# A hybrid encoder block on eight cores: attention turned by DMA, table products and two table copies moved to VectorE

## The chip, the cores and the metric

The kernel runs on the 8 cores of one Trainium2 chip. Each core computes one batch element from start to end, and the cores do not talk to each other. The metric is the device time of the slowest core, in microseconds (us).

## What is computed

One encoder layer over x of shape (8, 4096, 1024) in float32. Two branches share one normalised input: attention in a band of 128 positions to either side (8 query heads, 2 key/value heads, a learned sink), and a bidirectional state-space layer (S5, 32 groups of 16 channels, 64 complex states per group). They are gated, added, projected and followed by a gated feed-forward layer.

```
h = rmsnorm(x, norm1_g)
q, k, v, u, g_attn, g_ssm = split(h @ w_in)
attn = windowed_gqa(partial_rope(q), partial_rope(k), v, sink)      # |i-j| <= 128
ssm  = bidirectional_s5(u, lambda, dt, b, c, d, w_glu)
x = x + (sigmoid(g_attn) * (attn @ w_attn_branch) + sigmoid(g_ssm) * (ssm @ w_ssm_branch)) @ w_out
h2 = rmsnorm(x, norm2_g)
x = x + (silu(h2 @ w_ffn_gate) * (h2 @ w_ffn_up)) @ w_ffn_down
y = rmsnorm(x, norm_f_g)
```

## The kernel before

Every engine has a hand-written program, and each runs its instructions strictly in the written order; semaphores join them. The program has five stages, one after the other: projection (`pe_proj` and its partners), attention (`pe_attn`, `act_attn`, `dve_attn`, and the loop over b in `pool_program` and `sp_program`), scan, merge and feed-forward. The change touches the attention stage, and the loads at the start of the scan stage.

**Attention.** The loop runs over 64 iterations `it`, two per tile of 128 positions: n = it // 2 is the tile, kvh = it % 2 the key/value head. For each, TensorE makes up to three score tiles of 128 x 512 (`scores`), ScalarE takes their exponential into SBUF (`probs`), TensorE multiplies by the values into a PSUM bank that has two buffers (`out`), and VectorE takes the reciprocal of the row sums (`recip`) and scales the result into the bf16 tile `ao` (`norm`). `out(it)` waits for `norm(it - 2)`. When both heads of a tile are done, TensorE turns `ao` by four transposes into PSUM bank 5 (`ao_tr`), and VectorE copies the turned tile to `attnT` (`attnT_evac`).

**The tables.** Between these, the same loop builds the tables of the state-space layer: four iterations make one block b of two groups, 16 blocks in all. Each block has four table parts p, numbered n = 4b + p. A part is a sum of two products of 512 float32 elements per partition. GpSimd computes the first product into `pa2` (only for p < 3; `product` on VectorE does it for p = 3) and the second into `pb2`; VectorE adds them (`total`) and raises `tab_done`. Two buffers of each product let GpSimd start part n as soon as `total(n - 2)` is done. From the parts TensorE makes six output tables per block (`wt(b, e)`, e = 0 to 5, two PSUM banks in turn), which ScalarE copies to the SBUF tile `stage` (`w_evac`, counted by `wev_done`), and short convolution kernels (`kw`), which VectorE copies out (`k_evac`). VectorE works two parts ahead: in iteration `it` it makes part it + 2.

**SyncE** issues the stores per block: one of `stage` (`store_tab`, 1 MB) and nine small ones (`store_k`, runs of 32 bytes in DRAM). `total` of p = 2 may overwrite `stage` only when the store of two blocks earlier has landed (`tab_out`). After block 9 SyncE also loads two 1 MB tiles of h for the gates (`load_h`). GpSimd loads gate weights at b = 13.

**After attention** TensorE runs the first gate matmuls (`pe_gate`), then the scan stage, which reads the tables back (`load_tab`: per group one table load and two loads of the short kernels) in `S(g)` and `O(g)`.

In the trace the VectorE operations `total`, `product` and `norm` have one line, 1261, and are told apart by their shapes: 128x512 to bf16 is a `total`, 128x512 to f32 a `product`, 128x256 from PSUM a `norm`. `recip` is line 1267, `k_evac` lines 1305 and 1308, `attnT_evac` line 1314. GpSimd's first product is line 1537, its second 1538. ScalarE's exponential is line 878, its copies of the output tables lines 887 (e < 4) and 890 (e = 4, 5).

Of the kernel before, what the change touches and what calls it, by code (L numbers as in the profile page):

```python
# [37 lines left out]
def build():  # L38
# [26 lines left out]
    kp_d = nc.dram_tensor("kps", [32, 16, 31, 16], BF16, kind="Internal").ap()  # L65
# [5 lines left out]
    with st:  # L71
# [104 lines left out]
        ao = [view(R4 + 6144 + i * 1024, [512]) for i in range(2)]  # L176
# [22 lines left out]
        pa2 = [view(o, [2, 16, 16], F32) for o in (R4 + 28928, R2 + 50432)]  # L199
        pb2 = [view(R4 + 30976 + i * 2048, [2, 16, 16], F32) for i in range(2)]  # L200
        Kst = [view(R4 + 35072 + i * 256, [2, 2, 2, 16]) for i in range(2)]
        L0 = [view(R4 + 35584 + i * 64, [2, 16]) for i in range(2)]
# [7 lines left out]
        tabr = [view(R4 + i * 5120, [2560]) for i in range(4)]  # L210
# [45 lines left out]
        c_in, cb_in, c2_in, cb2_in = sem("c_in"), sem("cb_in"), sem("c2_in"), sem("cb2_in")  # L256
# [13 lines left out]
        rc_done, attn_done, aotr_done, attnT_done = sem("rc_done"), sem("attn_done"), sem("aotr_done"), sem("attnT_done")  # L270
# [3 lines left out]
        pa_done, pd_done, pb_done, tab_done = sem("pa_done"), sem("pd_done"), sem("pb_done"), sem("tab_done")  # L274
        wt_done, wev_done, kw_done, kev_done = sem("wt_done"), sem("wev_done"), sem("kw_done"), sem("kev_done")
# [5 lines left out]
        tb_in = [sem("tb_in%d" % k) for k in range(4)]  # L281
# [20 lines left out]
        sqn_done, rmn_done, rsn_done, xnn_done, nh_set = sem("sqn_done"), sem("rmn_done"), sem("rsn_done"), sem("xnn_done"), sem("nh_set")  # L302
# [43 lines left out]
        def store_k(eng, b, done):  # L346
            eng.wait_ge(kev_done, b + 1)
            for d in range(2):
                for kt in range(2):
                    i0 = 8 * kt + (15 if d == 0 else 0)  # L350
                    lo, hi = (1, 8) if (d, kt) == (0, 0) else ((0, 7) if (d, kt) == (1, 1) else (0, 8))
                    for gi in range(2):
                        dst = kp_d[2 * b + gi, :, i0 + lo:i0 + hi, :].rearrange("h l k -> l h k")
                        eng.dma_start(out=dst, in_=Kst[b % 2][lo * 16:hi * 16, d, kt, gi]).then_inc(done, 16)
            eng.dma_start(out=kp_d[2 * b:2 * b + 2, :, 15, :].rearrange("g h k -> h g k"), in_=L0[b % 2][0:16]).then_inc(done, 16)

# [6 lines left out]
        for _it, (_n, _k) in enumerate(its):  # L363
            for _d in taps(_n):
                score_no[_it, _d] = len(score_no)

# [1519 lines left out]
```

## Time and profile before

| | |
|---|---|
| median of 3 runs | 1887.74 us (1887.57 to 1896.11) |
| the profiled execution | 1886.36 us, span of its slowest core 1885.3 us |
| spans of the eight cores | 1876.3 to 1885.3 us, granted clock 0.991 to 0.994 |
| TensorE busy, whole span | 1795.9 us (95%) |
| VectorE, ScalarE, GpSimd busy | 844.6, 675.1, 449.9 us |
| projection stage | up to about 217 us |
| attention stage | about 217 to 388 us |
| scan, then merge | 413 to about 700, then to about 966 us |
| feed-forward | from about 981 us to the end |

The page's shares run over stages with different limits: the feed-forward stage is nearly half of the span and is TensorE alone, so the 95% say little about attention. What the change is worth has to be read between 217 and 388 us. In the rows below, "busy" counts overlapping instructions once; VectorE's next instruction usually begins up to 0.08 us before the one in front of it has ended. An idle time in square brackets stands with what ended it.

### The profile page before, as it was taken

What the parts mean: (1) busy time and instruction counts of PE and PEld (TensorE: products, weight loads), DVE (VectorE), ACT (ScalarE), POOL (GpSimd) and SP (SyncE); (2) the same over time, 40 slices, a digit from 0 to 9 for tenths busy, and PEclk for the clock granted to TensorE, in tenths of its full rate; (3) what the DMA queues carried; (4) which work ended last, traced back from release to release, by engine and by line L of the source; (5) the groups of instructions that cost most, each with busy time, mean ns of one, the idle gap of its engine ahead of it and who ended that gap; (6) DMA issues with size and microseconds to landing.
All of it is one profiled execution on the core that took longest, in us unless ns stands there. A gap on an engine that the chain in (4) does not pass through costs nothing.

```text
span 1885.3 us, 30747 instructions; the slowest of 8 cores (1876.3 to 1885.3 us)
## 1 busy us (share of the span) xinstructions
PE 1795.9 (95%) x10120; PEld 903.0 (48%) x10120; DVE 844.6 (45%) x1415; ACT 675.1 (36%) x1252; POOL 449.9 (24%) x465
## 2 busy tenths in 40 slices
PE   6989798799999999999999999999999999999998
PEld 3656455445555544444444444444444444444443
DVE  4887588646666625555632222322222222232222
ACT  3654498777777761101012121221212112121111
POOL 2000488645455523333430000000000000000000
PEclk9999899899999999999999999999999999999999
DMA  9533433674454459989899130212213022130201
GB/s 239 179 102 90 97 116 116 150 184 148 153 170 151 141 153 264 252 245 274 238 178 174 51 106 29 85 50 79 73 40 101 23 88 69 45 98 27 78 1 56
DMA packets 128796, 231.62 MB, mean 123 GB/s; under 512 B 51976, under 2 KB 87364, under 8 KB 121924
## 3 DMA queue, kind: packets, MB, share of 16 engines
q1 hardware_dynamic: 90724, 160.94, 27.4%
q0 software_dynamic: 24768, 28.88, 10.6%
q10 hardware_dynamic: 13152, 39.85, 5.7%
q8 instruction: 87, 1.43, 0.3%
q14 instruction: 65, 0.53, 0.1%
HBM read 174.59 MB, written 76.01 MB: 133 GB/s over the span
## 4 chain that ended last, share of the span: by engine, by line
PE 83%; DVE 4%; issue 4%; ACT 3%; DMA 3%; POOL 2%; SPq 0%; ACTq 0%; DVEq 0%; POOLq 0%
PE psum L787 16%; PE psum L770 16%; PE psum L775 16%; PE psum L596 11%; PE psum L707 6%; PE psum L721 6%; PE psum L436 2%; PE psum L476 2%; PE psum L693 2%; PE psum L613 1%; PE psum L479 1%; PE psum L408 1%; ACT arena L320 1%; PE psum L497 1%; DMA tabs<-arena 1%
## 5 line engine op out<-in xcount | busy, mean ns | idle before, releaser
L770 PE MATMUL psum<-arena 128*128 128x512 bf16 x1408 | 332.6, 379 | 1.8 <-DVE arena L1436 1.3
L775 PE MATMUL psum<-arena 128*128 128x512 bf16 x1408 | 332.6, 379 | 0.0
L1477 DVE TENSOR_TENSOR arena<-psum,arena 128x512 bf16<-128x512 f32 x176 | 121.8, 692 | 429.8 <-PE psum L775 418.5
L787 PE MATMUL psum<-arena 128*128 128x512 bf16 x1408 | 305.2, 379 | 0.0
L1029 ACT ACTIVATE arena<-psum 128x512 f32<-128x512 f32 x176 | 104.7, 596 | 439.2 <-PE psum L770 439.2
L596 PE MATMUL psum<-arena 128*128 128x512 bf16 x1024 | 232.8, 380 | 11.3 <-ACT arena L937 11.0
L770 PEld LDWEIGHTS psum<-arena 128*128 128x128 bf16 x1408 | 137.7, 98 | 168.3 <-issue 2.7
L775 PEld LDWEIGHTS psum<-arena 128*128 128x128 bf16 x1408 | 137.8, 98 | 166.1
L787 PEld LDWEIGHTS psum<-arena 128*128 128x128 bf16 x1408 | 137.8, 98 | 166.1
L1592 POOL TENSOR_SCALAR arena<-arena 128x1 f32<-128x1 f32 x64 | 12.2, 190 | 851.9 <-ACT arena L1037 517.7
L596 PEld LDWEIGHTS psum<-arena 128*128 128x128 bf16 x1024 | 99.4, 98 | 120.4 <-issue 14.0
L1037 ACT ACTIVATE arena<-arena 128x1024 bf16<-128x1024 f32 x32 | 33.8, 1057 | 291.7 <-DVE arena L1487 291.7
L1487 DVE TENSOR_TENSOR arena<-psum,arena 128x512 f32<-128x512 f32 x64 | 44.3, 692 | 169.2 <-PE psum L787 169.1
L1610 POOL TENSOR_TENSOR arena<-arena 128x512 bf16<-128x512 f32 x64 | 82.7, 1292 | 151.5 <-DVE arena L1421 151.3
L707 PE MATMUL psum<-arena 128*128 128x512 bf16 x512 | 112.5, 379 | 1.8 <-DVE arena L1411 1.8
L721 PE MATMUL psum<-arena 128*128 128x512 bf16 x512 | 112.0, 379 | 1.7 <-POOL arena L1610 1.7
L878 ACT ACTIVATE arena<-psum 128x512 bf16<-128x512 f32 x188 | 100.3, 640 | 19.4 <-PE psum L479 19.4
L408 PE MATMUL psum<-arena 128*128 128x512 bf16 x256 | 90.0, 396 | 7.4 <-DMA arena<-w_in 7.0
L1421 DVE TENSOR_TENSOR arena<-psum,arena 128x512 f32<-128x512 f32 x128 | 87.4, 690 | 21.1 <-PE psum L707 20.1
L1261 DVE TENSOR_TENSOR arena<-arena 128x512 bf16<-128x512 f32 (+1 forms) x80 | 88.9, 1111 | 17.9 <-DMA tabs<-arena 8.7
L937 ACT ACTIVATE arena<-psum 128x512 f32<-128x512 f32 x128 | 75.9, 594 | 41.4 <-PE psum L596 34.3
L1538 POOL TENSOR_TENSOR arena<-arena 128x512 f32<-128x512 f32 x64 | 87.2, 1371 | 2.2 <-DVE arena L1261 2.2
(150 smaller groups left out, 2212.6 us busy)
## 6 DMA issues: line engine op xcount, KB each, us to landing
arena<-x SPq DMA_DIRECT2D x64, 512.0 KB, 6.6
arena<-x2s SPq DMA_DIRECT2D x64, 512.0 KB, 4.3
tabs<-arena SPq DMA_DIRECT2D x16, 1024.0 KB, 4.3
arena<-tabs SPq DMA_DIRECT2D x32, 512.0 KB
sgs<-arena ACTq DMA_DIRECT2D x16, 1024.0 KB, 6.6
arena<-sgs SPq DMA_DIRECT2D x16, 1024.0 KB, 11.7
x2s<-arena ACTq DMA_DIRECT2D x32, 512.0 KB, 8.7
y<-arena SPq DMA_DIRECT2D x32, 512.0 KB, 2.6
```

The lines of the kernel that those rows point to most:

```text
L408: PE.matmul(pq, lhsT=lhs, rhs=wA[:, k, 0:512].rearrange("p (a j d) -> p j a d", a=2, j=4), start=k == 0, stop=k == 7)
L596: ins = PE.matmul(gate_bank(q), lhsT=wgc[m // 4][:, k, (m % 4) * 128:(m % 4 + 1) * 128], rhs=hTg[n % 2][:, k, :], start=k == 0, stop=k == 7)
L707: ins = PE.matmul(bank((6, 7, 0, 1)[q % 4]), lhsT=wbr[:, ki, mo * 128:(mo + 1) * 128], rhs=src[:, ki, cs], start=ki == 0, stop=ki == 3)
L721: ins = PE.matmul(bank(4 + half), lhsT=mgT[:, k, sub * 128:(sub + 1) * 128], rhs=wout[:, k, half * 512:(half + 1) * 512], start=k == 0, st ...
L770: ins = PE.matmul(bank(mo % 2), lhsT=wfg[mo // 4][:, k, ms], rhs=hh[:, k, :], start=k == 0, stop=k == 7)
L775: ins = PE.matmul(bank(2 + mo % 2), lhsT=wfu[mo // 4][:, k, ms], rhs=hh[:, k, :], start=k == 0, stop=k == 7)
L787: ins = PE.matmul(bank(4 + half), lhsT=aT[:, mo, sub * 128:(sub + 1) * 128], rhs=wfd[mo // 4][:, mo % 4, half * 512:(half + 1) * 512], sta ...
L878: A.activation(out=Pt[it % 2][d + 1], in_=bank(q % 3), func=AF.Exp, scale=0.125).then_inc(P_done, 1)
L1029: A.activation(out=sgf[mo % 2], in_=bank(mo % 2), func=AF.Silu).then_inc(sgf_done, 1)
L1261: return DV.tensor_tensor(out=out, in0=in0, in1=in1, op=op)
L1421: DV.tensor_tensor(out=t12[q % 4], in0=bank((6, 7, 0, 1)[q % 4]), in1=sgi[n % 2][br][:, mo, :], op=ALU.mult).then_inc(t12_done, 1)
L1477: DV.tensor_tensor(out=aT[:, mo, :], in0=bank(2 + mo % 2), in1=sgf[mo % 2], op=ALU.mult).then_inc(aT_done, 1)
```

## The change

- **Turned by DMA.** TensorE's transposes `ao_tr` and VectorE's copy `attnT_evac` are gone. SyncE issues one DMA transpose per tile (`turn_ao`), from SBUF to SBUF, ahead of `store_tab` in its queue. `ao` has four buffers instead of two; `norm` of head 0 waits for the transpose of four tiles earlier.
- **First product by VectorE.** GpSimd computes only the second product. VectorE computes the first of all four parts, into PSUM bank 5, which has become free, in one buffer; `total` reads it from there.
- **Two evacuations.** The output tables e = 4 and 5 of each block are copied by VectorE (`w_evac` in `dve_attn`) and no longer by ScalarE.
- **Short kernels.** `store_k` issues four DMAs per block instead of nine, with runs of 64 bytes. They are loaded per pair of groups (`load_kp`), by two DMAs in place of four, and TensorE reads them with a stride. SyncE's first loads for the scan are put in another order.
- Some semaphores are merged (`cb2_in` into `c2_in`, `nh_set` into `gz_done`).

The core of the diff:

```
-        ao = [view(R4 + 6144 + i * 1024, [512]) for i in range(2)]
+        ao = [view(R4 + 6144 + i * 1024, [512]) for i in range(2)] + [view(XS_OFF + 16384 + i * 1024, [512]) for i in range(2)]
...
@@ store_k
-                    lo, hi = (1, 8) if (d, kt) == (0, 0) else ((0, 7) if (d, kt) == (1, 1) else (0, 8))
-                    for gi in range(2):
-                        dst = kp_d[2 * b + gi, :, i0 + lo:i0 + hi, :].rearrange("h l k -> l h k")
-                        eng.dma_start(out=dst, in_=Kst[b % 2][lo * 16:hi * 16, d, kt, gi]).then_inc(done, 16)
-            eng.dma_start(out=kp_d[2 * b:2 * b + 2, :, 15, :].rearrange("g h k -> h g k"), in_=L0[b % 2][0:16]).then_inc(done, 16)
+                    i0, w = 8 * kt + (15 if d == 0 else 0), 7 if (d, kt) == (1, 1) else 8
+                    eng.dma_start(out=kp_d[b, :, i0:i0 + w].rearrange("h l g k -> l h (g k)"),
+                                  in_=Kst[b % 2][0:w * 16, d, kt].rearrange("p g k -> p (g k)")).then_inc(done, 16)
...
@@ pe_attn
-                if it >= 2 and it % 2 == 0:
-                    ao_tr(it // 2 - 1)
...
@@ O(g)
+                PE.wait_ge(kb_in[g // 2 % 2], 32 * (g // 4 + 1))
-                        PE.matmul(o, lhsT=X[:, kt, g, cs], rhs=T[:, 2048 + kt * 256:2304 + kt * 256], start=kt == 0, stop=False)
+                        PE.matmul(o, lhsT=X[:, kt, g, cs], rhs=kpr[g // 2 % 2][:, kt, :, g % 2, :], start=kt == 0, stop=False)
...
@@ act_attn
-                if o == 0 and b >= 1:
-                    w_evac(b - 1, 4)
-                    w_evac(b - 1, 5)
...
@@ dve_attn
-                if n >= 2 and kvh == 0:
-                    DV.wait_ge(aotr_done, n - 1)
+                if n >= 4 and kvh == 0:
+                    DV.wait_ge(aoT_in[n % 2], 16 * ((n - 4) // 2 + 1))
...
+            pa = bank(5).rearrange("p (g s h) -> p g s h", g=2, s=16)
+
+            def product(n):
+                ka, ca, _, _, _ = table_part(n // 4, n % 4)
+                if n >= 1:
+                    DV.wait_ge(tab_done, n)
+                tt(pa, ka, ca, ALU.mult).then_inc(pa_done, 1)
...
-                tt(dst.rearrange("p g (s h) -> p g s h", s=16), pa2[n % 2], pb2[n % 2], ALU.add).then_inc(tab_done, 1)
+                tt(dst.rearrange("p g (s h) -> p g s h", s=16), pa, pb2[n % 2], ALU.add).then_inc(tab_done, 1)
...
+            def w_evac(b, e):
+                DV.wait_ge(wt_done, 6 * b + e + 1)
+                c0 = 1536 + (e - 4) * 256
+                DV.tensor_copy(out=stage[b % 2][:, :, c0:c0 + 256], in_=bank(6 + e % 2).rearrange("p (g c) -> p g c", g=2)).then_inc(wevd_done, 1)
...
             for it in range(len(its)):
-                if it >= 3 and it % 2 == 1:
-                    attnT_evac((it - 3) // 2)
-                if it + 2 < len(its) and it % 4 == 1:
-                    product((it + 2) // 4)
+                if it + 2 < len(its):
+                    product(it + 2)
                 recip(it)
                 if it + 2 < len(its):
                     total((it + 2) // 4, (it + 2) % 4)
                 norm(it)
+                if it >= 4 and it % 4 == 0:
+                    w_evac(it // 4 - 1, 4)
+                    w_evac(it // 4 - 1, 5)
                 if it >= 4 and it % 4 == 1:
                     k_evac(it // 4 - 1, it)
...
@@ pool_program
-                    if p < 3:
-                        PL.tensor_tensor(out=pa2[n % 2], in0=ka, in1=ca, op=ALU.mult).then_inc(pa_done, 1)
                     PL.tensor_tensor(out=pb2[n % 2], in0=kb_, in1=cb, op=ALU.mult).then_inc(pb_done, 1)
...
@@ sp_program
+            def turn_ao(n):
+                SP.wait_ge(attn_done, 2 * n + 2)
+                SP.wait_ge(score_done, scores_through(min(2 * n + 3, 63)))
+                if n >= 2:
+                    SP.wait_ge(aoT_in[n % 2], 16 * (n // 2))
+                SP.dma_start_transpose(out=attnT[:, :, n * 128:(n + 1) * 128], in_=ao[n % 4]).then_inc(aoT_in[n % 2], 16)
...
             for b in range(16):
+                turn_ao(2 * b)
+                turn_ao(2 * b + 1)
                 store_tab(b)
```

VectorE before, twelve rows in the middle of the attention loop, from the `total` of part p = 2 to the copy of a turned tile in the next block. The row to bf16 of 128x2x256 or 128x512 that waits for `pb_done` is a `total`, the one that waits for `tab_done` alone a `product`, and those from PSUM of 128x256 are `norm`.

```order
L1261 TENSOR_TENSOR arena<-arena 128x2x256 [waits pa_done,pb_done,tab_done,tab_out1]
L1261 TENSOR_TENSOR arena<-psum,arena 128x256 [waits rc_done,aotr_done]
L1314 COPY arena<-psum 128x4x128 [waits aotr_done]
L1261 TENSOR_TENSOR arena<-arena 128x512 [waits tab_done]
L1267 RECIPROCAL arena<-psum 128x4 [waits pv_done,attn_done]
L1261 TENSOR_TENSOR arena<-arena 128x2x256 [waits pd_done,pb_done,tab_done]
L1261 TENSOR_TENSOR arena<-psum,arena 128x256 [waits rc_done]
L1305 CAST arena<-psum 128x128 [waits kw_done,kp_out0]
L1308 SCALAR_TENSOR_TENSOR arena<-arena,psum 16x16 x2
L1267 RECIPROCAL arena<-psum 128x4 [waits pv_done,attn_done]
L1261 TENSOR_TENSOR arena<-arena 128x512 [waits pa_done,pb_done,tab_done,wt_done,kw_done]
L1261 TENSOR_TENSOR arena<-psum,arena 128x256 [waits rc_done,aotr_done]
```

VectorE in the changed kernel, from the same `total` of the same block on; products are the rows into psum, and line 1282 is the copy of the output tables.

```order
L1242 TENSOR_TENSOR arena<-psum,arena 128x2x256 [waits pa_done,pb_done,tab_out1]
L1242 TENSOR_TENSOR arena<-psum,arena 128x256 [waits rc_done,aoT_in0]
L1282 CAST arena<-psum 128x2x256 [waits wt_done] x2
L1242 TENSOR_TENSOR psum<-arena 128x512 [waits tab_done]
L1248 RECIPROCAL arena<-psum 128x4 [waits pv_done,attn_done]
L1242 TENSOR_TENSOR arena<-psum,arena 128x2x256 [waits pa_done,pb_done]
L1242 TENSOR_TENSOR arena<-psum,arena 128x256 [waits rc_done]
L1289 CAST arena<-psum 128x128 [waits kw_done,kp_out0]
L1293 SCALAR_TENSOR_TENSOR arena<-arena,psum 16x16 [waits kev_done]
L1293 SCALAR_TENSOR_TENSOR arena<-arena,psum 16x16
L1242 TENSOR_TENSOR psum<-arena 128x512 [waits tab_done]
L1248 RECIPROCAL arena<-psum 128x4 [waits pv_done,attn_done]
```

A product now stands ahead of every `recip`, each `total` waits for the product just before it (`pa_done`), two copies have come in after the first `norm` of a block, and the copies of the turned tiles are gone.

SyncE before, one block: the table store and the nine short stores.

```order
L1686 DMA tabs<-arena 128x4096 [waits tab_done,wev_done]
L354 DMA kps<-arena 7x16x16 [waits kev_done]
L354 DMA kps<-arena 7x16x16
L354 DMA kps<-arena 8x16x16 x4
L354 DMA kps<-arena 7x16x16 x2
L355 DMA kps<-arena 16x2x16
```

SyncE in the changed kernel, one block.

```order
L1690 DMA_TRANSPOSE arena<-arena 128x4x128 [waits attn_done,score_done,aoT_in0]
L1690 DMA_TRANSPOSE arena<-arena 128x4x128 [waits attn_done,score_done,aoT_in1]
L1669 DMA tabs<-arena 128x4096 [waits tab_done,wev_done,wevd_done]
L350 DMA kps<-arena 8x16x32 [waits kev_done]
L350 DMA kps<-arena 8x16x32 x2
L350 DMA kps<-arena 7x16x32
```

Two transposes stand ahead of each table store, and four short stores behind it.

## Rows read from the trace of the kernel before

**Rows 1.** Windows: stretch, length, busy us per engine (instructions), TensorE clock, DMA share, GB/s
```profile
245.00:265.00 20.00, 18.10 (x209) 10.99 (x209) 17.30 (x38) 18.00 (x38) 17.09 (x14) 1.00 0.33 111
```
**Rows 2.** Waits, 217 to 393 us: engine and line, awaited: us, times, longest
```profile
ACT arena L878 <- PE psum L479: 19.4, 21, 3.2
...
PE psum L506 <- DVE arena L1261: 15.2, 16, 2.3
...
DVE arena L1261 <- DMA tabs<-arena: 8.7, 1, 8.7
```
**Rows 3.** Timeline of VectorE, the copies of `k_evac`: start, us, line, operation, shapes
```profile
238.73 0.28 DVE L1305 CAST arena<-psum 128x128 bf16<-128x128 f32 x1
...
248.66 0.28 DVE L1305 CAST arena<-psum 128x128 bf16<-128x128 f32 x1
...
258.59 0.27 DVE L1305 CAST arena<-psum 128x128 bf16<-128x128 f32 x1
...
386.50 0.28 DVE L1305 CAST arena<-psum 128x128 bf16<-128x128 f32 x1
```
**Rows 4.** Groups of instructions, whole trace: shapes xcount, busy us, mean ns, idle before
```profile
L1421 DVE TENSOR_TENSOR arena<-psum,arena 128x512 f32<-128x512 f32 x128 | 87.4, 690 | 21.1 <-PE psum L707 20.1 <-POOL arena L1610 0.7
...
L628 PE MATMUL psum<-arena 128*128 128x256 bf16 x128 | 24.4, 273 | 0.0
...
L1261 DVE TENSOR_TENSOR arena<-arena 128x512 f32<-128x512 f32 x16 | 18.4, 1153 | 0.0
L890 ACT CAST arena<-psum 128x512 bf16<-128x512 f32 x32 | 18.4, 671 | 1.4 <-PE psum L524 1.4
...
L506 PE MATMUL psum<-arena 128*128 128x128 bf16 x128 | 12.7, 223 | 15.2 <-DVE arena L1261 15.2
...
L1079 DVE CAST arena<-psum 128x512 bf16<-128x512 f32 x16 | 11.0, 688 | 19.2 <-PE psum L436 19.2
```
**Rows 5.** Timeline of VectorE at the start and end of the stage
```profile
217.78 1.54 DVE L1261 TENSOR_TENSOR arena<-arena 128x512 bf16<-128x512 f32 x1
...
222.88 1.39 DVE L1261 TENSOR_TENSOR arena<-arena 128x512 bf16<-128x512 f32 x1 [0.99 <-POOL arena L1538]
224.20 0.41 DVE L1261 TENSOR_TENSOR arena<-psum,arena 128x256 bf16<-128x256 f32 x1
224.54 1.49 DVE L1261 TENSOR_TENSOR arena<-arena 128x512 f32<-128x512 f32 x1
...
384.64 0.68 DVE L1261 TENSOR_TENSOR arena<-arena 128x512 f32<-128x512 f32 x1
...
385.56 0.69 DVE L1261 TENSOR_TENSOR arena<-arena 128x512 bf16<-128x512 f32 x1
```
**Rows 6.** Timeline of GpSimd over the product of 224.54 us
```profile
224.42 1.06 POOL L1537 TENSOR_TENSOR arena<-arena 128x512 f32<-128x512 f32 x1 [0.69 <-DVE arena L1261]
225.44 1.50 POOL L1538 TENSOR_TENSOR arena<-arena 128x512 f32<-128x512 f32 x1
```
**Rows 7.** Timeline of SyncE's queue around the pause; last, a transpose of 128x1024 elsewhere
```profile
328.69 5.70 SPq L354 DMA_DIRECT2D kps<-arena  x8
...
335.09 1.28 SPq L1698 DMA_DIRECT2D arena<-hTs  x2
336.52 3.13 SPq L1686 DMA_DIRECT2D tabs<-arena  x1
...
1096.27 1.22 SPq L1774 DMA_TRANSPOSE arena<-arena  x1
```
**Rows 8.** The chain that ended last: start, us, what
```profile
336.52 14.90 DMA tabs<-arena
```
**Rows 9.** Timeline of TensorE, first gate after attention
```profile
388.00 1.89 PE L596 MATMUL psum<-arena 128*128 128x512 bf16 x8
```
**Rows 10.** Windows with TensorE partly idle, columns as in rows 1
```profile
96.00:104.00 8.00, 5.97 (x71) 4.68 (x72) 4.44 (x10) 5.86 (x14) 0.00 (x0) 1.00 0.53 162
...
354.00:358.00 4.00, 2.14 (x9) 1.00 (x9) 3.69 (x10) 0.99 (x2) 3.31 (x3) 0.50 1.24 277
```

## What the change does to the time

> **What bounds the kernel now.** I read the windows of the attention stage first, since the 95% of TensorE come from elsewhere. In a steady stretch all four engines are busy 85 to 90% of the time [rows 1], so the question is which of them waits for which. The waits answer it: ScalarE's idle time there is for score matmuls (19.4 us), and TensorE's is at its transposes, which wait for VectorE's `norm` (15.2 us) [rows 2]. So ScalarE is the bound, with a gap once per block that comes from TensorE standing at `ao_tr`, in order, before the next scores. One block of four iterations takes 9.93 us, from one `k_evac` to the next (258.59 - 248.66) [rows 3]. From block 0 to block 14 it is 386.50 - 238.73 = 147.77 us; 14 x 9.93 = 139.0, so 8.75 us are lost besides. They are one pause: a table store issued at 336.52, just behind two 1 MB loads of h at 335.09 [rows 7], lands 14.90 us later [rows 8], and a `total` waits 8.7 us for it [rows 2].
>
> **What comes off ScalarE and TensorE.** ScalarE loses two copies per block (32 x 671 ns in 16 blocks, 1.34 us at most per block [rows 4]); its busy 18.00 of 20 us [rows 1] are 8.94 us per block, so 7.6 remain. TensorE's 18.10 of 20 are 8.99 per block, less eight transposes (12.7 us in 16 blocks, 0.79) [rows 4]: 8.2. Taken alone, this would take away the gap. What is late next is VectorE, so I lay out its new order step by step.
>
> **VectorE's iteration.** T is the end of a `total`. `norm` begins at T - 0.07 and the instruction behind it 0.33 later, at T + 0.26 (224.20 to 224.54 is 0.34) [rows 5]. That instruction is now a `product`, with both inputs in SBUF. GpSimd begins its own product as soon as the `total` is done: 222.88 + 1.39 = 224.27, GpSimd begins at 224.42 [rows 5, 6], so at T + 0.15, ahead of VectorE. The price of a product in that position is in the trace once per block. Begun 0.12 us after GpSimd it takes 1.49 us, while with GpSimd silent it takes 0.68 [rows 5]. The ends tell how: GpSimd ended at 225.48, the product at 224.54 + 1.49 = 226.03, 0.55 later; and GpSimd's next, begun at 225.44, took 1.50 instead of 1.06 [rows 5, 6]. They take turns. So the product ends at T + 0.15 + 1.06 + 0.55 = T + 1.76. From a product's end to the `total` behind it are 0.24 us with three semaphore waits (384.64 + 0.68 to 385.56) [rows 5]; I estimate 0.07 for each wait more or less, so 0.17 with two waits (p = 1, 3), 0.24 (p = 2), 0.31 (p = 0). The `total` now has one input in PSUM; such an operation takes 690 ns beside a busy GpSimd (line 1421) [rows 4], so it does not take turns. One iteration is 1.76 + 0.17 + 0.69 = 2.62 us (p = 1), 2.69 (p = 2) and 2.76 (p = 0; `k_evac` before it fits into the time in which GpSimd holds VectorE off anyway: 0.28 and two short operations end near T + 1.0). For p = 3 two copies stand ahead, 688 ns each [rows 4], 0.60 from start to start: the product begins at T + 1.46, after GpSimd, ends at T + 2.15, and the iteration is 2.15 + 0.17 + 0.69 = 3.01. The block is 2.62 + 2.69 + 2.76 + 3.01 = **11.08 us**, against 9.93. ScalarE (7.6) and TensorE (8.2) fit below it, and so does GpSimd: 4 x 1.06.
>
> A product that writes PSUM is not in the trace. Bounds: reading PSUM costs the same 0.69 as SBUF alone (690 ns against 0.69) [rows 4, 5], so I take no difference; at worst 0.07 us each, 0.3 per block and 4 us in all, and I see no reason for a gain.
>
> The Trainium skill, page "SBUF — State Buffer", section "Who interferes with whom", says that VectorE and GpSimd share a pair of ports as a lock, and that the one that comes second is held until the first has finished. That is the reading above, and it speaks against this change. The other reading, a slowdown in proportion, would take the mean of the 16 products and is the rival of the mean price below.
>
> **The pause.** `store_k` had nine issues of 0.71 us (5.70 for eight) [rows 7]; four take 2.9. So the loads of h start 3.5 us earlier after `k_evac`, and the loop that runs towards the waiting `total` is slower. From the end of `k_evac` in block 9 to that `total`, seven iterations later, are 17.4 us by the steps above. The loads start at +2.9; from the first load's issue to the store's landing took 336.52 + 14.90 - 335.09 = 16.3 us [rows 7, 8], so it lands at +19.2 at the latest, and at about +18.4 if the store's end needs less. I keep 1.0 us of the 8.7, with ends 0 and 3. The new transposes stand ahead of `store_tab` on SyncE: one of twice the size took 1.22 us to issue [rows 7], so SyncE has at most 2.4 + 0.4 + 2.9 us per block of 11. What queues behind them is the table store, whose own wait for VectorE's copies ends later. `norm` waits for a transpose of four tiles earlier, 8 iterations, some 20 us.
>
> **Start and end.** Before, 224.20 - 217.78 = 6.4 us lie between the first `total` and the first `norm` [rows 5]. Now three pairs of product and `total` stand there: 1.6 us each with the ports free, 2.6 with a turn, so 4.8 to 7.0; TensorE is also cold there in both kernels. I take +0.4, with ends -1.6 and +3. At the end, gate 0 begins 1.5 us after the last block's `k_evac` (388.00 - 386.50) [rows 3, 9]; without `ao_tr` between, and once more behind it, 0.8 less.
>
> **The rest.** The first gates, 24 us of TensorE work, hide the new order of the scan's loads as they hide the old one; uncovered, a table load would cost some us once. The scan's short kernels come in half as many DMAs. Their strided reading is unknown: 128 matmuls of 273 ns [rows 4], so 0 to 35 us if their time doubled in full. I take 0, as no wait in the trace is put down to the reading of an operand. The merged semaphores cost nothing: their loads are issued together, 1 us apart.
>
> **Sum.** Start 0.4 + fourteen blocks 155.1 + pause 1.0 - before 147.77 - end 0.8 = **+7.9 us**. The profiled execution would go from 1886.36 to 1894.3. It lies 1.4 us below the median of the three runs; against the median 1887.74 I predict 1895.6 us, 0.4% more. A measurement of this kernel can tell about 0.5% (9.4 us) from no change, so this is just inside.
>
> **Rivals.**
> - *Mean price.* The 16 products take 1153 ns on average [rows 4]. If that were the price everywhere, two iterations would be 0.35 shorter, the block 10.4, fourteen blocks 9.8 us less: 1886 us, no change. For it: it is an average over the same neighbours. Against it: every contended product read singly ends 0.55 us after GpSimd.
> - *No contention.* With 0.68 for each product the block is 9.3 us (two iterations 0.80 shorter, one 0.14); then 1895.6 - 14 x 1.74 = 1871 us, faster. It needs GpSimd to begin after VectorE, against the 0.11 us lead above.
> - *The pause stays.* If the store of block 10 falls behind the transposes and the loads as it does now, the 7.7 us that I let go stay: 1903 us, slower. It decides from a pause above 2.5 us. For it: the store still stands behind the same 2 MB. Against: the loads start earlier and the waiting `total` comes later.
> - *TensorE at 1.2 GHz.* VectorE as the bound leaves TensorE waiting in each iteration, 8.2 of 11.1 us busy. Its clock was 0.50 at 354 to 358 us, after it had stood still for the pause, but 1.00 at 96 to 104 us with 5.97 of 8 us busy [rows 10]. At the low level 8.2 would be 16.4 us, above VectorE's 11.1, and the stage some 70 us longer if it stayed so: 1966 us. A part of this belongs to the slow side of the range. The page "TensorE: Matmul & The Clock Gate" of the Trainium skill, section "A second HAM failure mode: psum-queue depth-cycling", describes such swings of the clock from small idle times.
> - *Strided reading* at half of its bound costs 17 us: 1913.
>
> **How the numbers follow.** Chances: the turn-taking block with most of the pause gone 0.60 (1890 to 1901, a third of it above 1897.2); mean price 0.13; no contention 0.08; the pause stays 0.10; the low clock 0.04; strided reading 0.05. Slower by over 0.5%: 0.20 + 0.10 + 0.04 + 0.05 = 0.39. Faster by over 0.5% (below 1878.3): 0.08 and 0.04 of the mean price, 0.12. Within: 0.49. The range 1879 to 1908 leaves out no contention, the low clock, and the worst of strided reading.
>
> **What would show it.** The block from `k_evac` to `k_evac` (11.1, not 9.9); products of about 1.5 us in three of four iterations and 0.7 after the copies; `total` at 0.69; VectorE without idle time and ScalarE and TensorE with some 3 us of it per block; TensorE's clock at 1.00; the wait of `total` for the table store at most 3 us. A block near 9.9 or below would say that the products do not take turns; a block above 11.5 that another wait has come in.

## The result and the profile after

| | kernel before | changed kernel |
|---|---|---|
| median of 11 runs each, on one chip | 1896.11 us | 1900.99 us |
| ratio, 95% interval | | 1.0054 (1.0036 to 1.0071) |
| profiled execution | 1886.36 us | 1900.49 us |
| span of its slowest core | 1885.3 us | 1899.4 us (core 1) |

The medians are over all runs; ratios and single times, here and below, leave out the runs that a lower clock on one die made clearly longer, and the last experiment is read on the die without it. The change costs about half a per cent, some 10 us by the ratio. The predicted +7.9 us is 1.0042, inside the interval.

The window that answers to [rows 1], core 1 (stretch, length, busy us per engine with instructions, TensorE clock, DMA share, GB/s):

```profile
245.00:265.00 20.00, 15.16 (x165) 8.57 (x166) 18.83 (x40) 15.88 (x32) 7.89 (x8) 1.00 0.40 130
```

VectorE went from 17.30 to 18.83 of 20 us, while TensorE, ScalarE and GpSimd, in that order 18.10, 18.00 and 17.09 before, are down to 15.16, 15.88 and 7.89. VectorE is the bound. Its order of events over one block, on the timeline of core 1 (start, us, line, operation, shapes; a row of x2 is a `total` with the `norm` behind it):

```profile
258.30 1.02 DVE L1242 TENSOR_TENSOR arena<-psum,arena 128x512 bf16<-128x512 f32 x2
259.24 0.28 DVE L1289 CAST arena<-psum 128x128 bf16<-128x128 f32 x1
...
259.91 0.83 DVE L1242 TENSOR_TENSOR psum<-arena 128x512 f32<-128x512 f32 x1
...
261.05 1.02 DVE L1242 TENSOR_TENSOR arena<-psum,arena 128x512 bf16<-128x512 f32 x2 [0.23 <-PE psum L511]
261.99 1.51 DVE L1242 TENSOR_TENSOR psum<-arena 128x512 f32<-128x512 f32 x1
...
263.67 1.02 DVE L1242 TENSOR_TENSOR arena<-psum,arena 128x512 bf16<-128x512 f32 x2
264.61 1.51 DVE L1242 TENSOR_TENSOR psum<-arena 128x512 f32<-128x512 f32 x1
...
266.36 1.02 DVE L1242 TENSOR_TENSOR arena<-psum,arena 128x512 bf16<-128x512 f32 x2 [0.16 <-issue]
267.30 1.28 DVE L1282 CAST arena<-psum 128x512 bf16<-128x512 f32 x2
268.50 0.69 DVE L1242 TENSOR_TENSOR psum<-arena 128x512 f32<-128x512 f32 x1
...
270.30 0.28 DVE L1289 CAST arena<-psum 128x128 bf16<-128x128 f32 x1
```

The same stretch on GpSimd, its one product per part:

```profile
261.89 1.06 POOL L1520 TENSOR_TENSOR arena<-arena 128x512 f32<-128x512 f32 x1 [1.70 <-DVE arena L1242]
264.51 1.06 POOL L1520 TENSOR_TENSOR arena<-arena 128x512 f32<-128x512 f32 x1 [1.56 <-DVE arena L1242]
267.20 1.05 POOL L1520 TENSOR_TENSOR arena<-arena 128x512 f32<-128x512 f32 x1 [1.63 <-DVE arena L1242]
```

From `k_evac` to `k_evac` are 270.30 - 259.24 = 11.06 us (9.93 before [rows 3]). Two of the four products take 1.51 us: GpSimd began 0.10 us ahead (261.89 against 261.99), was done at 262.95, and the product ended at 263.50, 0.55 us later. The product after `k_evac` comes later and takes 0.83, but it too ends 0.55 us behind GpSimd, which was done at 261.89 - 1.70 = 260.19; the one after the two copies comes when GpSimd is done (267.20 + 1.05 = 268.25) and takes 0.69.

The groups of the changed kernel that answer to [rows 4] (shapes, count, busy us, mean ns, idle before):

```profile
L1242 DVE TENSOR_TENSOR psum<-arena 128x512 f32<-128x512 f32 x64 | 72.3, 1130 | 0.2
L1242 DVE TENSOR_TENSOR arena<-psum,arena 128x512 bf16<-128x512 f32 x64 | 44.2, 691 | 11.2 <-PE psum L511 3.2 <-issue 2.6 <-DMA tabs<-arena 2.1
L617 PE MATMUL psum<-arena 128*128 128x256 bf16 x128 | 24.4, 273 | 0.0
```

A `total` with one input in PSUM takes 691 ns on average, against 1100 before. The matmuls that now read the short kernels with a stride take 273 ns, as they did without.

The waits of 217 to 396 us that answer to [rows 2] (engine and line, awaited: us, times, longest):

```profile
POOL arena L1520 <- DVE arena L1242: 103.5, 60, 2.9
...
ACT arena L868 <- PE psum L478: 27.2, 31, 1.8
PE psum L511 <- DVE arena L1282: 19.3, 15, 2.4
ACT arena L876 <- PE psum L511: 18.3, 32, 1.9
...
DVE arena L1242 <- DMA tabs<-arena: 2.1, 2, 1.4
```

GpSimd waits for VectorE for 103.5 us of this stage. ScalarE waits for score matmuls (line 478) longer than before, and now for table matmuls (line 511) too, which wait for VectorE's copies. The pause for the table store is still there, 2.1 us in two waits against 8.7 in one. SyncE's queue at that place (start, us, line):

```profile
319.17 2.58 SPq L1690 DMA_TRANSPOSE arena<-arena  x2
...
340.66 1.29 SPq L1683 DMA_DIRECT2D arena<-hTs  x2
342.16 4.87 SPq L1690 DMA_TRANSPOSE arena<-arena  x2
347.23 0.73 SPq L1669 DMA_DIRECT2D tabs<-arena  x1
...
358.00 0.34 SPq L1669 DMA_DIRECT2D tabs<-arena  x1
```

GpSimd issues the first load of gate weights between these two stores:

```profile
354.38 0.94 POOL L343 DMA_DIRECT2D arena<-w_in  x1
```

The stage's start on VectorE, against [rows 5], and on GpSimd; then its end on TensorE, against [rows 9], and the window ahead of that end:

```profile
218.51 0.69 DVE L1242 TENSOR_TENSOR psum<-arena 128x512 f32<-128x512 f32 x1
...
220.17 0.70 DVE L1242 TENSOR_TENSOR psum<-arena 128x512 f32<-128x512 f32 x1
...
222.71 1.02 DVE L1242 TENSOR_TENSOR arena<-psum,arena 128x512 bf16<-128x512 f32 x2
```
```profile
216.24 2.07 POOL L1520 TENSOR_TENSOR arena<-arena 128x512 f32<-128x512 f32 x2 [9.47 <-PE psum L448]
220.21 4.39 POOL L1520 TENSOR_TENSOR arena<-arena 128x512 f32<-128x512 f32 x3 [1.90 <-DVE arena L1242]
```
```profile
392.30 0.59 PE L511 MATMUL psum<-arena 128*128 128x256 bf16 x2 [1.88 <-DVE arena L1282]
...
395.37 0.38 PE L493 MATMUL psum<-arena 128*128 128x264 bf16 x1 [0.96 <-DVE arena L1293]
...
396.41 3.15 PE L584 MATMUL psum<-arena 128*128 128x512 bf16 x8
```
```profile
389.00:396.00 7.00, 4.16 (x46) 2.53 (x46) 6.03 (x15) 2.74 (x5) 1.52 (x3) 0.72 0.74 86
```

To see where the 14 us between the two profiled executions lie, I read the same milestones on the timelines of all eight cores of each and took the means. The mean spans differ by 15.1 us (1896.0 - 1880.9), and the rows of the table add up to that within 0.2.

| stretch, mean of eight cores | before | after | difference |
|---|---|---|---|
| end of the projection's last transpose to the first `k_evac` | 23.1 | 21.1 | -2.0 |
| first `k_evac` to that of block 14 | 146.0 | 158.9 | +12.9 |
| (of which beyond 9.93 or 11.06 in the two blocks after block 9) | (8.0) | (3.2) | (-4.8) |
| that `k_evac` to gate 0 | 1.5 | 1.9 | +0.4 |
| gate 0 to the first scan matmul | 25.3 | 26.3 | +1.0 |
| scan and merge, to the first feed-forward matmul | 549.4 | 549.6 | +0.2 |
| first feed-forward matmul to the first down matmul | 77.7 | 80.5 | +2.8 |

### The profile page after: what moved, and what is told of

Same layout as the page of the kernel before. It is cut to its first block, busy times and chain, and to the rows that moved or that the text cites. A ratio compares the mean times of both kernels' runs of the same rounds, so it can differ in the third digit from the quotient of the medians.

```text
span 1899.4 us, 30442 instructions; the slowest of 8 cores (1892.4 to 1899.4 us)
## 1 busy us (share of the span) xinstructions
PE 1789.9 (94%) x9992; PEld 894.1 (47%) x9992; DVE 877.3 (46%) x1463; ACT 663.6 (35%) x1220; POOL 381.2 (20%) x412
## 4 chain that ended last, share of the span: by engine, by line
PE 77%; DVE 9%; issue 6%; ACT 3%; DMA 3%; POOL 1%; DVEq 0%; SPq 0%; ACTq 0%; POOLq 0%
PE psum L777 16%; PE psum L760 16%; PE psum L765 16%; PE psum L584 10%; PE psum L709 6%; PE psum L695 6%; DVE psum L1242 3%; PE psum L435 2%; PE psum L681 1%; PE psum L601 1%; DVE arena L1282 1%; DVE arena L1242 1%; PE psum L407 1%; ACT arena L319 1%; DVE arena L1083 1%
## 5 line engine op out<-in xcount | busy, mean ns | idle before, releaser
L868 ACT ACTIVATE arena<-psum 128x512 bf16<-128x512 f32 x188 | 98.9, 599 | 28.1 <-PE psum L478 27.2
L1520 POOL TENSOR_TENSOR arena<-arena 128x512 f32<-128x512 f32 x64 | 68.6, 1072 | 113.1 <-DVE arena L1242 103.5
L983 ACT ACTIVATE arena<-psum 128x512 bf16<-128x512 f32 x32 | 19.0, 597 | 189.4 <-PE psum L681 189.4
```

The costliest lines, as they stand in the source:

```text
L868: A.activation(out=Pt[it % 2][d + 1], in_=score_bank(q), func=AF.Exp, scale=0.125).then_inc(P_done, 1)
```

## The experiments

The theory: VectorE's product with both inputs in SBUF and GpSimd's product take turns, and GpSimd starts first, so that the time for which they meet sets the block. The first rival: VectorE simply has too much work. A second question is whether the gap that I read in the kernel before came from TensorE's transposes. Blocks are from `k_evac` to `k_evac`; "loss" is what the two blocks after block 9 take beyond two ordinary ones, mean of the cores. Intervals are of 95%. The kernels in which GpSimd writes zeros leave out its products.

| kernel | block, us | loss, us | ratio to the kernel before |
|---|---|---|---|
| before | 9.93 | 8.0 | 1 |
| changed | 11.06 | 3.2 | 1.0054 (1.0036 to 1.0071) |
| turning by DMA alone | 10.21 | 5.3 | 1.0013 (1.0001 to 1.0025) |
| turning and copies | 10.69 | 4.5 | one run: 1896.72 beside 1886.91 us |
| turning and products | 10.69 | 3.5 | 1.0034 (1.0022 to 1.0046) |
| changed, GpSimd delayed | 9.27 | 9.8 | 0.9944 (0.9926 to 0.9962) |
| changed, GpSimd writes zeros | 9.27 | 10.5 | one run: 1874.81 beside 1886.91 us |
| before, GpSimd writes zeros | 8.93 | 10.1 | one run: 1868.21 beside 1886.91 us |
| GpSimd delayed, copies on ScalarE | 8.83 | 8.9 | 0.9908 (0.9877 to 0.9938) |
| the same, h loads in quarters | 8.83 | 6.3 | 0.9875 (0.9847 to 0.9902) |
| the same, weight load later | 8.83 | 0.0 | 0.9905 (0.9874 to 0.9935) |

### GpSimd delayed

```
                     if n >= 2:
                         PL.wait_ge(tab_done, n - 1)
+                        PL.wait_ge(pa_done, n)
                     PL.tensor_tensor(out=pb2[n % 2], in0=kb_, in1=cb, op=ALU.mult).then_inc(pb_done, 1)
```

> The changed kernel, but GpSimd's product n starts only when VectorE's product n-1 is done, so that the two no longer meet. Nothing is left out and no work is moved. Turn-taking: the product takes 0.68 us wherever it stands, the iterations become 1.81, 1.88, 2.61 and 3.01 us, the block from k_evac to k_evac 9.3 us instead of 11.06, and fourteen blocks save 24.5 us; the pause for the table store grows back by about 3 us, so the time is about 21 us below the changed kernel, 0.994 of the kernel before. Too much work on VectorE (the instructions cost what they cost, and when GpSimd runs does not matter): the block stays at 11.06 us and the ratio at 1.005, or it grows where a total now waits for GpSimd.

The block is 9.27 us and the ratio 0.9944. VectorE and GpSimd on their timelines (core 1):

```profile
262.04 0.69 DVE L1242 TENSOR_TENSOR psum<-arena 128x512 f32<-128x512 f32 x1
...
262.90 1.02 DVE L1242 TENSOR_TENSOR arena<-psum,arena 128x512 bf16<-128x512 f32 x2
263.84 0.69 DVE L1242 TENSOR_TENSOR psum<-arena 128x512 f32<-128x512 f32 x1
```
```profile
262.87 1.05 POOL L1521 TENSOR_TENSOR arena<-arena 128x512 f32<-128x512 f32 x1 [0.88 <-DVE psum L1242]
```

GpSimd's product now lies beside `total` and `norm`, which read PSUM, and both sides keep their uncontended times. One wait, with no work moved, turns a loss into a gain: VectorE had the time for this work, and the rival of too much work falls. The loss after block 9 grows by 6.6 us, not 3, as the faster loop reaches the same store sooner.

### Turning and products, copies back on ScalarE

```
+            # act_attn, at the start of block b, and once more for block 15
+                if o == 0 and b >= 1:
+                    w_evac(b - 1, 4)
+                    w_evac(b - 1, 5)
...
             # dve_attn
-                if it >= 4 and it % 4 == 0:
-                    w_evac(it // 4 - 1, 4)
-                    w_evac(it // 4 - 1, 5)
```

> The changed kernel, but the two output-table copies per block are back on ScalarE. Nothing is left out. Turn-taking: the copies stood in time in which GpSimd held the product off anyway; without them the product of that iteration takes its turn too (1.5 us instead of 0.69), the iteration falls from 3.01 to 2.62 and the block from 11.06 to 10.7 us, 5 us in all, 1.0025 of the kernel before. Too much work on VectorE: two copies of 0.60 us less per block give 9.9 us, 16 us in all, 0.997 of the kernel before.

The block is 10.69 us, so two copies of 0.60 us give back 0.37. The product that had stood behind them (VectorE, then GpSimd, core 1):

```profile
265.59 1.51 DVE L1251 TENSOR_TENSOR psum<-arena 128x512 f32<-128x512 f32 x1
```
```profile
265.49 1.06 POOL L1519 TENSOR_TENSOR arena<-arena 128x512 f32<-128x512 f32 x1 [1.63 <-DVE arena L1251]
```

It now comes 0.10 us behind GpSimd and waits its turn like the others.

### Both edits

> Both edits: GpSimd's product n starts after VectorE's product n-1, and the two copies per block are on ScalarE. Nothing is left out. Turn-taking: VectorE needs 9.3 - 1.2 = 8.1 us per block, so ScalarE, with the 8.94 us of busy time that it had before the change, becomes the bound: block 8.9 to 9.2 us, 27 us less than the changed kernel in fourteen blocks, some 5 us of it given back in the pause for the table store, 0.993 of the kernel before. Too much work on VectorE: 9.9 us per block as with the copies moved alone, 0.997.

The edits are the two above together. The block is 8.83 us, just under the low end of what I expected, and ScalarE has become the bound (window of core 1, columns as above):

```profile
245.00:265.00 20.00, 19.43 (x215) 11.10 (x212) 17.29 (x43) 20.00 (x42) 9.53 (x9) 1.00 0.46 143
```

ScalarE is busy for 20.00 of 20 us. This version beats both kernels.

### The turning alone

The products go back to GpSimd (p < 3) and the copies to ScalarE; what is left of the change is `turn_ao` with the deeper `ao`, and the short kernels' layout.

```
+                    if p < 3:
+                        PL.tensor_tensor(out=pa2[n % 2], in0=ka, in1=ca, op=ALU.mult).then_inc(pa_done, 1)
                     PL.tensor_tensor(out=pb2[n % 2], in0=kb_, in1=cb, op=ALU.mult).then_inc(pb_done, 1)
...
-                tt(dst.rearrange("p g (s h) -> p g s h", s=16), pa, pb2[n % 2], ALU.add).then_inc(tab_done, 1)
+                tt(dst.rearrange("p g (s h) -> p g s h", s=16), pa2[n % 2], pb2[n % 2], ALU.add).then_inc(tab_done, 1)
```

> Of the change only the turning by DMA (with the short kernels' new layout and loads): the first products are GpSimd's again for three of four parts, the fourth is VectorE's from and to SBUF, the copies are ScalarE's. Nothing is left out. If what the change gained is TensorE's freedom from the transposes, ScalarE (8.94 us of work per block) loses the gap that ended with a late score matmul: block 9.0 to 9.3 us against 9.93, 10 us less than the kernel before in fourteen blocks, ratio 0.994 to 0.996, the pause as before. If ScalarE's gap had another cause (VectorE's norm, late behind the contended product), the block stays at 9.9 us and the ratio at 1.000.

Neither came. The block did not fall, and did not stay at 9.93 either: it rose to 10.21. On VectorE, a `total` and the product behind it (core 1), and TensorE's largest wait for another engine between 245 and 327 us:

```profile
259.94 1.33 DVE L1252 TENSOR_TENSOR arena<-arena 128x512 bf16<-128x512 f32 x1 [0.74 <-POOL arena L1523]
...
261.52 1.49 DVE L1252 TENSOR_TENSOR arena<-arena 128x512 f32<-128x512 f32 x1
```
```profile
PE psum L494 <- DVE arena L1300: 15.5, 9, 1.7
```

With the transposes gone TensorE waits for VectorE longer than before, at another place (the same stretch of the kernel before has 6.7 us at the transposes). The totals read two SBUF tiles here and take 1345 ns on average (1100 before): they wait for GpSimd's two products, and the next products wait for them. So it was not the transposes that held the block at 9.93 us; what held it is not shown by this run.

### The kernel before, GpSimd writes zeros

```
-                        PL.tensor_tensor(out=pa2[n % 2], in0=ka, in1=ca, op=ALU.mult).then_inc(pa_done, 1)
-                    PL.tensor_tensor(out=pb2[n % 2], in0=kb_, in1=cb, op=ALU.mult).then_inc(pb_done, 1)
+                        PL.memset(pa2[n % 2], 0.0).then_inc(pa_done, 1)
+                    PL.memset(pb2[n % 2], 0.0).then_inc(pb_done, 1)
```

> The kernel before, but both of GpSimd's products are replaced by filling the same tiles with zeros; both products of GpSimd are left out, nothing else is changed, and the transposes stay on TensorE. The prediction said that the block of 9.93 us is ScalarE's 8.94 us plus a gap that TensorE's transposes make; turning by DMA alone then had to shorten it and lengthened it to 10.21 us. If the true cause is that VectorE's totals and its product take turns with GpSimd, the block now falls to 8.9 to 9.2 us with the transposes in place. If the transposes themselves make the gap, it stays above 9.7 us.

With all transposes in place the block is 8.93 us, and the window of core 1 shows ScalarE without a gap:

```profile
245.00:265.00 20.00, 19.77 (x235) 12.29 (x233) 15.00 (x41) 20.00 (x42) 7.95 (x16) 1.00 0.34 111
```

The gap of the kernel before came from its totals and products on VectorE and GpSimd. GpSimd's instruction is also shorter here (0.52 us), so this kernel doesn't separate the turns from GpSimd's own length. The next one does so for the changed kernel; for the kernel before it stays open.

### The changed kernel, GpSimd writes zeros

```
-                    PL.tensor_tensor(out=pb2[n % 2], in0=kb_, in1=cb, op=ALU.mult).then_inc(pb_done, 1)
+                    PL.memset(pb2[n % 2], 0.0).then_inc(pb_done, 1)
```

> The changed kernel, but GpSimd fills pb2 with zeros instead of multiplying: the second products are left out, everything else stays, and GpSimd's instruction starts at the same point. It writes the same tile and reads nothing from SBUF. If VectorE's product is held off by GpSimd's reading, it takes 0.68 us in all four iterations and the block is 9.3 us, as with the delayed start. If any work of GpSimd, or writing alone, holds it off, or if VectorE has too much work, the products stay at 1.5 us in the middle iterations and the block at 11.06.

The block is 9.27 us, the same as with GpSimd delayed. GpSimd, then VectorE (core 1):

```profile
270.85 0.53 POOL L1520 MEMSET arena<- 128x512 f32 x1 [2.08 <-DVE arena L1242]
```
```profile
270.98 0.69 DVE L1242 TENSOR_TENSOR psum<-arena 128x512 f32<-128x512 f32 x1
```

All 64 products average 689 ns. The memset is shorter than GpSimd's product, but it still begins 0.13 us ahead and lies over the first 0.40 us of VectorE's product. Held off until then, the product would end 0.55 us behind it, at 271.93; it ends at 271.67, uncontended. It is GpSimd's reading that holds VectorE off. The Trainium skill, page "SBUF — State Buffer", section "Who interferes with whom", says that a GpSimd instruction that only writes does not contend with a VectorE instruction with two inputs in SBUF; the trace agrees.

### Turning and copies

The edit is that of the turning alone, with the copies left on VectorE.

> Of the change the turning by DMA and the two copies on VectorE; the first products are where they were before (GpSimd for three of four parts). Nothing is left out. The block with the turning alone is 10.21 us, with turning and products 10.69, with all three 11.06. If the loop of VectorE and GpSimd that take turns is the bound, the two copies (0.60 us each) add between 0.4 us (GpSimd's two products run beside them) and 1.2 us: 10.6 to 11.4. If ScalarE were the bound, taking two copies off it would shorten the block below 10.2 us.

The block is 10.69 us, inside the expected range. With the other corners: turning alone +0.28, copies on top +0.48, products on top +0.48, all three +1.13. Each part lengthens the block as long as VectorE and GpSimd meet.

### The h loads in quarters

```
-                if b == 9:
+                if 9 <= b < 13:
                     SP.wait_ge(score_done, scores_through(31))
-                    load_h(0)
-                    load_h(1)
+                    load_h(0, b - 9)
+                    load_h(1, b - 9)
```

> The version with the delayed GpSimd products and the copies on ScalarE, and besides the two 1 MB loads of h after block 9 cut into eight quarters, two behind the table store of each of the blocks 9 to 12. Nothing is left out, the bytes are the same. That version has a block of 8.83 us and loses 8.9 us (mean of the cores) in the two blocks after block 9. If this is because one table store stands behind 2 MB of loads, the loss falls below 2 us and the time by 7 to 9 us: 0.987 of the kernel before. If the loss is the transfer time itself, and only its place is chosen by the order, it spreads over four blocks and the ratio stays at 0.991.

The block after block 10 lost nothing any more, but the next one lost 6.3 us. On core 0 VectorE waits there for the table store again, and GpSimd had issued a 1 MB weight load shortly before:

```profile
DVE arena L1251 <- DMA tabs<-arena: 8.3, 2, 8.2
```
```profile
324.41 0.94 POOL L343 DMA_DIRECT2D arena<-w_in  x1
```

So the first expectation failed in size: the loss fell by 2.6 us, not by 7. The ratio of 0.9875 is close to the 0.987 that went with it, but its interval overlaps that of the version without this edit.

### The weight load later

```
-                if b == 13:
-                    PL.wait_ge(score_done, scores_through(47))
-                    load_w(win_d[:, 2304:2816], wgc[2], wg_in[2])
...
+            PL.wait_ge(score_done, scores_through(47))
+            load_w(win_d[:, 2304:2816], wgc[2], wg_in[2])
             PL.wait_ge(score_done, len(score_no))
             load_w(win_d[:, 2816:3328], wgc[3], wg_in[3])
```

> The version with delayed GpSimd products, the copies on ScalarE and the h loads in quarters, and besides the 1 MB load of gate weights that GpSimd issued at block 13 goes behind GpSimd's last product. Nothing is left out. With the h loads in quarters the block after block 10 lost nothing any more (8.83 us), but the next one lost 6.3 us (mean of the cores): there the last quarters meet this weight load. If that meeting is the cause, block 0 to block 14 falls from 129.2 to about 124 us and the time by 4 to 6 us, ratio about 0.985. If gate 8, which needs these weights some 15 us after gate 0, now waits for them instead, the gain is given back between gate 0 and the scan (25.2 us now, 28 to 31 then), ratio 0.987 or more.

The loss is gone: 8.83 us in both blocks, and 123.4 us from block 0 to block 14. The ratio in the table is over all eight cores and can't be set beside the one above it. On the mean of cores 4 to 7, from gate 0 to the scan the time rose to 29.9 us, and from the first `k_evac` to the end of the merge are 706.7 us, against 704.3 without this edit. The gain is given back, in part as I said: on cores 4 and 6 gates wait 3.3 us for the weights, on core 5 0.7, on core 7 not at all. There another wait ends last. On core 4, then on core 7, between 355 and 392 us:

```profile
PE psum L584 <- DMA arena<-w_in: 3.3, 2, 2.9
```
```profile
POOL arena L1529 <- DMA tabs<-arena: 28.6, 1, 28.6
...
PE psum L601 <- POOL arena L1529: 7.7, 1, 7.7
```

On core 7 GpSimd waits for the last table stores, which now share the transfers with 2 MB of weights, and the scan's first matmul waits for the memsets behind that wait. Here, moving the transfers moved the wait with them.

## Why the prediction came out right, and where it did not

**The block**, the main term, held: 11.06 us against 11.08. The iterations read from the `total` rows above are 263.67 - 261.05 = 2.62 (p = 1), 2.69 (p = 2) and 3.00 (p = 3), and 261.05 - 258.30 = 2.75 for p = 0, against 2.62, 2.69, 3.01 and 2.76. The mechanism was then shown by taking it away in two ways, by delay and by leaving out GpSimd's reads, which both give 9.27 us (9.3 in the rival of no contention). One sign was off without harm: products of about 1.5 us came in two of four iterations, not three. For p = 0 `k_evac` stands in the time in which GpSimd holds VectorE off, as laid out, so the product begins later and is shorter (0.83), and ends where the sum has it.

**A product into PSUM** costs no more than one into SBUF, and a `total` from PSUM takes no turn: 0.69 and 691 ns.

**What bounds the kernel before** was misread, in the step "Taken alone, this would take away the gap". TensorE did wait for `norm` at its transposes, but without the transposes the block is 10.21 us, and with them, GpSimd writing zeros, 8.93. So `norm` was late because of the totals and products ahead of it, on VectorE and GpSimd. How much of that is turns and how much GpSimd's own length is not shown. The step did no harm to the sum, as VectorE's new order was laid out by itself.

**The pause** was mis-sized: 1.0 us, inside ends of 0 and 3; measured 1.8 on core 1 (11.54 + 12.35 for the two blocks less twice 11.065) and 3.2 on average. It was not one pause before either: the two blocks are 7.8 and 2.1 us longer there on core 1, and block 14 is 1.0 us shorter, which nets to the 8.75. After, it has two halves. In the block with the first wait, 1.6 of the 3.2, the step that failed is "the table store, whose own wait for VectorE's copies ends later". Behind the loads of h the two transposes take 4.87 us instead of 2.58, so on core 1 the store is issued at 347.23, 0.85 us after those copies ended (345.11 + 1.28 = 346.39 us on VectorE's timeline). On four cores it is 2.9 to 3.3 us, and they lose 1.9 to 2.9 us there; the other four, with 0.5 to 1.3, lose 0.2 to 1.2. The other half, 1.7 us in the block behind it, the prediction did not have. The next store, issued at 358.00, lands 10.0 us later where an ordinary one takes 3.9, while the gate weights that GpSimd asked for at 354.38 take 13.5 us to land. The last two experiments show that meeting in another version: there the loss goes when the weights are moved. The slower loop did hide a part: the kernels with DMA transposes and blocks of 10.2 us and more lose 3.2 to 5.3 us, those of 9.27 and 8.83 us with undivided loads 8.9 to 10.5.

**The start** was mis-sized: +0.4, measured -2.0 on average. From the first product to the first `norm` are 222.71 + 0.69 - 0.07 - 218.51 = 4.8 us, the low bound of 4.8 to 7.0. GpSimd had filled both of its buffers by 218.31, so VectorE came first: the product of 220.17 began 0.04 us ahead of GpSimd and took 0.70, and GpSimd was the one held (4.39 us for three). I had counted with a turn in the middle of the range. TensorE's clock, low there in both kernels as the prediction says, was so for a shorter time: 0.53 from 225 to 232 us before, 0.50 from 225 to 228 and 0.96 from 228 to 232 after (core 1). What that gave was not taken apart.

**The end** had the wrong sign: -0.8, measured +1.4 (0.4 before gate 0 and 1.0 behind it). The transposes are gone, but TensorE waits for VectorE's last copies and `k_evac` instead, 1.88 and 0.96 us. In the window that holds these waits TensorE was busy for 4.16 of 7 us and the granted clock was 0.72, between its two levels of 1.2 and 2.4 GHz, and gate 0 took 3.15 us instead of 1.89. The rival of the low clock named this for the loop. In the steady loop it didn't come: 1.00 with 15.16 of 20 us busy. It came for a short time after the pause, as before (0.53 from 356 to 363 us on core 6; 0.53 from 351 to 362 on core 1 of the kernel before), and at the end. On all eight cores the first gate took between 2.75 and 3.62 us.

**Strided reading** cost nothing: 273 ns in both kernels.

**Not foreseen**: the feed-forward's first down matmul comes 2.8 us later after its first matmul (80.5 against 77.7). The diff changes only a semaphore there. The traces show where it lies. ScalarE waits there for a reload of x2 from DRAM, and TensorE, behind it, stands still for 4.62 us on core 1 (0.49 before). TensorE's idle time in this stretch is 3.2 us on the mean of the cores, 1.3 before, and on four cores the granted clock falls behind it (0.81 from 985 to 1003 us on core 1), on one before. ScalarE, then TensorE, core 1:

```profile
992.95 1.06 ACT L1000 ACTIVATE arena<-arena 128x1024 bf16<-128x1024 f32 x1 [10.73 <-DMA arena<-x2s]
```
```profile
994.73 3.57 PE L760 MATMUL psum<-arena 128*128 128x512 bf16 x8 [4.62 <-ACT arena L1010]
```

That wait of ScalarE is 5.7 to 11.5 us over the cores and versions, and the stretch 77.9 to 80.4 on the means of the others; whether the change or chance lengthened it is open.

Two blocks of fourteen, 7 and 14, take 11.42 instead of 11.06 us: a `total` begins 0.35 us later there, with nothing in the trace that it waits for. With GpSimd delayed, or writing zeros, the same two blocks are longer by as much; with the copies back on ScalarE blocks 3, 8 and 13 are. Its cause stays open.

The misses on start (-2.4 from the forecast), pause (+2.2), end (+2.2) and feed-forward (+2.8) are each a quarter or more of the forecast, and only one is on the fast side. With 0.7 for the two longer blocks, and 1.8 because the sum set out from the 147.77 us of core 1 where the mean of the cores is 146.0, they lift the 7.9 us to about the 15.1 between the mean spans. The profiled execution went up by 14.1 us; the ratio, about 10 us, lies between that and the sum. So the block was foreseen, but that the total came so close to the ratio is in part luck.

## What to carry to other kernels

Before work goes from GpSimd to VectorE, look at which operations on both sides read SBUF and which of them starts first: the price of a product here was 0.69 or 1.51 us by 0.1 us of lead, and one wait that orders the two was worth more than the whole change. A wait in the trace names the last link of a chain, so take the named cause away, or lay out its partner, before believing that its engine is the bound. When a transfer is moved out of one pause, ask which store stands behind it in the next.

## What the runs showed that I had not expected

- A copy from SBUF to SBUF with one input takes its turn as well. The f32 to bf16 copy of 128x512 at the start of `dve_attn` takes 0.42 us with GpSimd silent (changed kernel with zeros) but 1.03 us beside a product of GpSimd (kernel before), and 0.84 us beside two memsets (kernel before with zeros), ending at 217.41, 0.28 us after the second (VectorE, then GpSimd, core 1). The Trainium skill, page "SBUF — State Buffer", section "Who interferes with whom", says that copies and casts can go into modes that use both ports and that they then contend with GpSimd; the 0.84 us beside memsets, which only write, agrees.

```profile
216.57 0.84 DVE L1323 CAST arena<-arena 128x512 bf16<-128x512 f32 x1
```
```profile
216.61 0.52 POOL L1538 MEMSET arena<- 128x512 f32 x1
```

- GpSimd pays as well when it comes second: 1.50 us instead of 1.06 in the kernel before [rows 6], 4.39 us for three at the start of the changed one, and 1287 ns on average for its second product with the turning alone.
- SyncE's issue of a DMA transpose is not a fixed price: two took 2.58 us in an ordinary block and 4.87 us (6.96 on core 0) behind two 1 MB loads.
